# K projection by rows of the weights into five PSUM banks, in an encoder block on eight cores

## Chip, cores and metric

The kernel runs on the 8 cores of one Trainium2 chip, each with 128 of the 1024 rows of the sequence. Its time is in device microseconds (us) of the slowest core.

## The reference

One layer of a streaming encoder. A normalised input goes through one projection into six parts; a short gated convolution takes three of them, banded attention with eight heads the other three; both results, normalised in groups of 64, go through an output projection, and an MLP with a squared relu follows. In float32:

```
xn = rms_norm(x, norm_mix_g)
b, c, h, q, k, v = split(xn @ w_in)          # six parts of 512 columns
y_conv = b * (conv3(c * h, conv_w) + conv_b) # causal, depthwise, 3 taps
q, k = rms_norm(q, q_norm_g), rms_norm(k, k_norm_g)   # per head of 64
y_attn = band_attention(q, k, v, rel_bias)   # own chunk of 64 and 8 to the left
y = concat(group_norm(y_conv), group_norm(y_attn))
x = x + y @ w_out
out = x + (relu(rms_norm(x, norm_mlp_g) @ w_mlp_in) ** 2) @ w_mlp_out
```

## The kernel before

Every core computes its own tile of 128 rows and, for keys and values, the four tiles to its left, so K and V are projected for NS = 5 tiles (tile 0, OWN, is its own). TensorE (PE) multiplies in fp32r. For accuracy each operand is split into a high part (a rounded copy, by ScalarE) and a low part (the rest, by VectorE, DVE, or GpSimd, POOL), and each product is three matmuls of 128x512: high by high, low x by high w, high x by low w (lines 931 to 933). They sum up in a bank of PSUM, which has eight.

Weights come in groups of 1 MB (4 row blocks of 128, 512 columns), numbered in the order of use: K is groups 0 and 1, C 2 and 3, H 4 and 5, B 6 and 7, Q 8 and 9, V 10 and 11, the output projection 12 to 15, the MLP 16 to 47. SP issues the loads into seven slots (later ten) as the group that held a slot is used up; ScalarE makes the high part (`high`, one of four buffers), DVE the low part of the first three blocks and POOL that of the fourth (`low`). The first two groups come in eight blocks (`first_hi`, `first_low`).

x comes twice: transposed (`xT`), for the projections, and by rows (`xtok`), from which `stats` makes each row's norm factor, applied behind the projection. The transposed x is multiplied by the gains, split, and used as the stationary operand. Its loads are `X_UNITS`: half tiles (4 of 8 channel blocks) of tiles 0 and 1, then tiles 2, 3 and 4 whole. The multiplication by gains (`x_gain`) is DVE's for two of the seven and POOL's for the others.

The K projection goes tile by tile: tiles 0 and 1 by halves in turn (as weights arrive), then 2, 3 and 4. When a tile is done, its norm starts: ScalarE squares (`norm_square`), DVE sums by head (`norm_sum`), ScalarE takes the root (`deviation`), DVE scales (`norm_scale`, three instructions), PE transposes (`key_transposes`), ScalarE and DVE keep high and low half (`keep_high`, `keep_low`). These steps are written by hand between the others on each engine; tiles 0 and 1 are transposed inside the projections of tiles 3 and 4:

```
for t in range(2, NS):
    pe.wait_ge(s["x_lo"], t + 3)
    if t == NS - 1:
        pe.wait_ge(s["norm_done"], 1)
    for a in range(2):
        op = group(ps[:, K_BANK[t]], W_K + a, x_part(t, a), a == 0, a == 1, wait=False)
```

C, H, B and Q follow for the own tile (`simple`), C and H with two extra matmuls a block for the last two rows of the tile before (`xext`, four columns: two high, two low), which the convolution needs. DVE forms `u` = c·h and, by way of two small DMAs, `up` for the two rows of before (L773 to L782). SP shifts u by one and two rows, and POOL computes the convolution in seven instructions, the taps (L400, `tap`): two need only u, five the shifted rows. The last gives `y_done`. It is squared, summed, scaled (L568, L793) and transposed by PE between the two halves of V's third tile (`transposes(N_CONV, ...)`). Scores, softmax, values, output projection and MLP come behind.

## Time and profile before

| | |
|---|---|
| median of 3 runs | 243.88 us (242.45 to 244.47) |
| the profiled execution's own time | 241.0 us |
| its span, core 7 | 239.2 us |
| spans of cores 0 to 7 | 236.5, 239.1, 239.0, 239.0, 237.0, 235.9, 236.1, 239.2 us |
| granted TensorE clock of cores 0 to 7 | 0.986, 0.979, 0.986, 0.986, 1.0, 0.986, 0.986, 0.979 |
| busy: PE, weight load, DVE, ScalarE, POOL | 93%, 74%, 78%, 61%, 54% of the span |
| DMA | 60.5 MB, 253 GB/s over the span |

The span is from the first to the last instruction of the slowest core; 1.8 us of the execution's time lie around it. The clock is that which the chip granted to TensorE, 1 being 2.4 GHz and 0.5 being 1.2 GHz. A busy share is an average over stages with different limits. In a row of the timeline stand start and duration, the engine, the line of the kernel, the operation, what it writes and reads, and in brackets the idle time before it and what ended that. A PE row's duration overlaps that of the next; the distance of starts is the pace.

### The profile page before, as it was taken

What the parts mean: (1) busy time and instruction counts of PE and PEld (TensorE: products, weight loads), DVE (VectorE), ACT (ScalarE), POOL (GpSimd) and SP (SyncE); (2) the same over time, 40 slices, a digit from 0 to 9 for tenths busy, and PEclk for the clock granted to TensorE, in tenths of its full rate; (3) what the DMA queues carried; (4) which work ended last, traced back from release to release, by engine and by line L of the source; (5) the groups of instructions that cost most, each with busy time, mean ns of one, the idle gap of its engine ahead of it and who ended that gap; (6) DMA issues with size and microseconds to landing.
All of it is one profiled execution on the core that took longest, in us unless ns stands there. A gap on an engine that the chain in (4) does not pass through costs nothing.

```text
span 239.2 us, 2778 instructions; the slowest of 8 cores (235.9 to 239.2 us)
## 1 busy us (share of the span) xinstructions
PE 222.6 (93%) x1048; PEld 178.1 (74%) x1048; DVE 187.1 (78%) x191; ACT 145.4 (61%) x159; POOL 129.1 (54%) x64
## 2 busy tenths in 40 slices
PE   7569999999997699999999998999998999999994
PEld 7447888666775488888998766787877877778783
DVE  0659587899999617552774699999999999999962
ACT  2455979369972265737344387498766777768700
POOL 1123523147899991044700288559997657574630
PEclk9779999999999799999999999999999999999999
DMA  4999999999785934416776699999999999990002
GB/s 117 204 350 295 326 316 349 342 323 340 233 269 200 304 166 164 115 50 189 274 278 200 242 314 325 307 333 347 342 342 332 348 336 334 340 367 15 0 0 88
DMA packets 11748, 60.50 MB, mean 253 GB/s; under 512 B 1493, under 2 KB 1749, under 8 KB 5718
## 3 DMA queue, kind: packets, MB, share of 16 engines
q1 hardware_dynamic: 11590, 60.31, 75.7%
q8 instruction: 8, 0.13, 0.2%
q10 hardware_dynamic: 144, 0.01, 0.1%
q14 instruction: 6, 0.05, 0.1%
HBM read 59.26 MB, written 0.52 MB: 250 GB/s over the span
## 4 chain that ended last, share of the span: by engine, by line
PE 46%; DVE 21%; ACT 9%; POOL 6%; issue 6%; DMA 5%; SPq 5%; DVEq 0%; ACTq 0%; POOLq 0%
PE ps L931 13%; PE ps L933 12%; PE ps L932 12%; DVE wlo L668 8%; ACT whi L444 6%; DMA xraw<-xT 5%; DVE wlo_more L668 4%; PE ps L1043 4%; POOL wlo L396 3%; POOL t L400 3%; SPq L312 2%; DVE hid L902 2%; PE ps L1023 2%; PE ps L1034 2%; SPq L305 2%
## 5 line engine op out<-in xcount | busy, mean ns | idle before, releaser
L396 POOL TENSOR_TENSOR wlo<-raw,whi 128x512 fp32r<-128x512 f32 (+1 forms) x37 | 87.1, 2361 | 74.0 <-ACT whi L444 73.9
L444 ACT ACTIVATE whi<-raw 128x2048 fp32r<-128x2048 f32 (+1 forms) x45 | 75.2, 1685 | 15.2 <-PE ps L933 10.5
L668 DVE TENSOR_TENSOR wlo<-raw,whi 128x1536 fp32r<-128x1536 f32 x36 | 75.2, 2113 | 7.1 <-ACT whi L444 6.9
L931 PE MATMUL ps<-whi,xhi 128*128 128x512 f32 x112 | 47.0, 420 | 9.0 <-DVE wlo L662 5.1
L933 PE MATMUL ps<-wlo,xhi 128*128 128x512 f32 x112 | 45.5, 406 | 0.0
L932 PE MATMUL ps<-whi,xlo 128*128 128x512 f32 x112 | 45.3, 405 | 0.0
L931 PEld LDWEIGHTS ps<-whi,xhi 128*128 128x128 f32 x112 | 22.2, 198 | 17.1 <-issue 4.1
L931 PE MATMUL ps<-whi,hT 128*128 128x512 f32 x64 | 26.1, 407 | 2.6 <-DVE hT L878 1.4
L933 PEld LDWEIGHTS ps<-wlo,xhi 128*128 128x128 f32 x112 | 22.0, 196 | 5.0
L931 PE MATMUL ps<-whi,hidT 128*128 128x512 f32 x64 | 25.6, 400 | 0.0
L932 PEld LDWEIGHTS ps<-whi,xlo 128*128 128x128 f32 x112 | 22.3, 199 | 4.3
L932 PE MATMUL ps<-whi,hT 128*128 128x512 f32 x64 | 25.0, 391 | 0.0
L932 PE MATMUL ps<-whi,hidT 128*128 128x512 f32 x64 | 24.9, 390 | 0.0
L396 POOL TENSOR_TENSOR wlo_more<-raw_more,whi 128x512 fp32r<-128x512 f32 x9 | 19.8, 2203 | 4.8 <-ACT whi L444 4.8
L668 DVE TENSOR_TENSOR wlo_more<-raw_more,whi 128x1536 fp32r<-128x1536 f32 x9 | 21.7, 2440 | 0.0
L933 PE MATMUL ps<-wlo,hidT 128*128 128x512 f32 x52 | 20.3, 391 | 0.0
L405 POOL TENSOR_TENSOR xraw<-xraw,pv 128x1024 f32<-128x1024 f32 (+1 forms) x5 | 9.1, 1815 | 20.6 <-DMA xraw<-xT 20.6
L444 ACT ACTIVATE whi<-raw_more 128x2048 fp32r<-128x2048 f32 x9 | 17.1, 1913 | 2.8 <-PE ps L933 2.8
L931 PEld LDWEIGHTS ps<-whi,hT 128*128 128x128 f32 x64 | 12.0, 188 | 8.2 <-DVE hT L878 2.2
L933 PE MATMUL ps<-wlo,hT 128*128 128x512 f32 x40 | 15.6, 390 | 0.0
L931 PEld LDWEIGHTS ps<-whi,hidT 128*128 128x128 f32 x64 | 12.0, 188 | 2.5 <-DVE hidT L906 0.2
L932 PEld LDWEIGHTS ps<-whi,hidT 128*128 128x128 f32 x64 | 12.0, 188 | 2.3
(116 smaller groups left out, 333.2 us busy)
## 6 DMA issues: line engine op xcount, KB each, us to landing
raw<-w_all SPq DMA_DIRECT2D x37, 1024.0 KB, 10.0
raw_more<-w_all SPq DMA_DIRECT2D x9, 1024.0 KB, 9.4
bias<-bias SPq DMA_DIRECT2D x8, 320.0 KB, 3.5
raw<-w_all SPq DMA_DIRECT2D x8, 256.0 KB, 10.2
xback<-xtok SPq DMA_DIRECT2D x4, 512.0 KB, 13.7
xraw<-xT SPq DMA_DIRECT2D x3, 512.0 KB, 12.1
xraw<-xT SPq DMA_DIRECT2D x4, 256.0 KB, 8.4
cprm<-convp SPq DMA_DIRECT2D x1, 1024.0 KB, 7.6
```

Source lines behind the costliest of these rows:

```text
L305: sp.dma_start(xraw[:, t, k], xT[t][:, k]).then_inc(xT_in[n], 16)
L312: sp.dma_start(raw[:, n // GK, n % GK], w_all[n // GK][:, n % GK]).then_inc(first_in[n], 16)
L396: nc.gpsimd.tensor_tensor(low_of(g)[:, j], raw_of(g)[:, j], whi[:, g % NHI, j].bitcast(F32), ALU.subtract).then_inc(s["lo_p"], 1)
L400: nc.gpsimd.tensor_tensor(o[:, :], a, b, op).then_inc(s[sem], 1)
L405: nc.gpsimd.tensor_tensor(xraw[:, t, k], xraw[:, t, k], per_tile(pv[:, G_MIX + k.start:G_MIX + k.stop], k.stop - k.start), ALU.mult).then_ ...
L444: return act.activation(o, i, ACT.Copy, **kw)
L668: vec.tensor_tensor(low_of(g)[:, j], raw_of(g)[:, j], whi[:, g % NHI, j].bitcast(F32), ALU.subtract).then_inc(s["lo_v"], 1)
L902: vec.tensor_tensor(hid2[:, f % 2], hid[:, f % 2], hid[:, f % 2], ALU.mult).then_inc(s["hid_done"], 1)
L931: mm(o, lhs(0, j), hi_, start=start and j == 0, stop=False)
L932: mm(o, lhs(1, j), hi_, start=False, stop=False)
L933: last = mm(o, lhs(0, j), lo_, start=False, stop=stop and j == GK - 1)
L1043: op = mm(ps[:, O_BANK[n // HPART], o], pT[:, n % 2, j * P:(j + 1) * P], V[:, NS - 1 - j, n * HD:(n + 1) * HD], start=(j == 0), stop=(j == ...
```

## The change

K is projected by rows of the weights: for each of the eight blocks of 128 channels, all five tiles are multiplied with it, into five PSUM banks at once. x comes in eight pieces, one for each block, with the 640 rows of all tiles (320 KB), each followed by its 256 KB of weights. The gains are no longer a step of their own: ScalarE scales as it makes the high part, and DVE subtracts in one instruction with the scaling. POOL has no part in x. The tiles are finished together at the last block; norms, transposes and kept halves come behind it, inside C and H:

```diff
-WARM = 12
+WARM = 18
...
-        K_BANK = (0, 1, 2, 3, 0)
-        C_BANK, H_BANK, B_BANK, Q_BANK = 1, 2, 3, 0
+        K_BANK = (0, 1, 2, 3, 4)
+        C_BANK, H_BANK, B_BANK, Q_BANK = 5, 1, 2, 3
...
+            for k in range(KD):
+                x_unit(k)
+                first_weights(k)
+            for t in range(NS):
+                x_rows(t)
...
+                copy(xhi[:, k], xraw[:, k], scale=pv[:, G_MIX + k:G_MIX + k + 1]).then_inc(s["x_hi"], 1)
...
+                vec.scalar_tensor_tensor(xlo[:, k], xraw[:, k], pv[:, G_MIX + k:G_MIX + k + 1], xhi[:, k].bitcast(F32),
+                                         ALU.mult, ALU.subtract).then_inc(s["x_lo"], 1)
...
+            for k in range(KD):
+                half, j = k // GK, k % GK
+                pe.wait_ge(s["x_lo"], k + 1)
+                for t in range(NS):
+                    op = group(ps[:, K_BANK[t]], W_K + half, x_part(t, half), half == 0, half == 1,
+                               rows=range(j, j + 1), wait=t == 0)
...
+                pe.wait_ge(*wait)
+                for half in range(2):
+                    for r in range(2):
+                        op = group(ps[:, bank], g0 + half, x_part(OWN, half), half == 0, half == 1,
+                                   rows=range(2 * r, 2 * r + 2), ext=ext)
+                        if r == 0 and len(between) > half:
+                            key_transposes(between[half])
...
+            simple(C_BANK, W_C, (s["ext_sum"], 1), "c", (0, 1))
+            key_transposes(2)
+            simple(H_BANK, W_H, (s["norm_done"], 2), "h", (3, 4))
```

So key tiles 0 and 1 are transposed inside C, tile 2 behind it, 3 and 4 inside H. The extra rows of C and H now share one bank (eight columns of `xext`, the other part's four being zero), ScalarE copies them out, and three small DMAs and two additions of 512 columns replace one DMA and one addition of 1024. One part of y has a place of its own (`ygain`, `yT0`) instead of reusing that of x. The split of group 13 moves from the softmax stage to between q's norm and its kept halves.

DVE behind the K projection, before (L677 sums, L682 to L689 scale, L668 is `low`, L699 `keep_low`):

```order
L677 TENSOR_REDUCE nss<-nsq 128x8 [waits nsq_done]
L682 RECIPROCAL nrs<-nsd 128x8 [waits nsd_done]
L685 TENSOR_SCALAR nrs<-nrs,rx 128x8 [waits nrec_done]
L689 TENSOR_TENSOR nrm<-ps,nrs 128x512 [waits nrec_done]
L668 TENSOR_TENSOR wlo<-raw,whi 128x1536 [waits w_hi]
L699 TENSOR_TENSOR kS<-ps,kS 64x4x128 [waits tp_hi]
L699 TENSOR_TENSOR kS<-ps,kS 64x4x128
L668 TENSOR_TENSOR wlo<-raw,whi 128x1536 [waits w_hi]
```

This is the third tile's norm; those of the first two stand ahead, among the low parts of x. Now, from the split of C's first group on (L616 is `low`, L625 sums, L630 to L637 scale):

```order
L616 TENSOR_TENSOR wlo<-raw,whi 128x1536 [waits w_hi]
L625 TENSOR_REDUCE nss<-nsq 128x8 [waits nsq_done] x2
L630 RECIPROCAL nrs<-nsd 128x8 [waits nsd_done]
L633 TENSOR_SCALAR nrs<-nrs,rx 128x8 [waits nrec_done]
L637 TENSOR_TENSOR nrm<-ps,nrs 128x512 [waits nrec_done]
L616 TENSOR_TENSOR wlo<-raw,whi 128x1536 [waits w_hi]
L630 RECIPROCAL nrs<-nsd 128x8 [waits nsd_done]
L633 TENSOR_SCALAR nrs<-nrs,rx 128x8 [waits nrec_done]
L637 TENSOR_TENSOR nrm<-ps,nrs 128x512 [waits nrec_done]
```

The norms of tiles 0 and 1 stand behind C's first split, and none is ahead of the last low part of x.

DVE at the previous rows' sums, before (L780 and L782 make `up`):

```order
L668 TENSOR_TENSOR wlo<-raw,whi 128x1536 [waits w_hi]
L780 TENSOR_TENSOR ext<-ext,extl 2x1024 [waits ext_low]
L782 SCALAR_TENSOR_TENSOR up<-ext,rext 2x512 [waits ext_sum]
L668 TENSOR_TENSOR wlo<-raw,whi 128x1536 [waits w_hi] x2
L677 TENSOR_REDUCE nss<-nsq 128x8 [waits nsq_done]
```

and now, where the reduction begins the norm of q:

```order
L616 TENSOR_TENSOR wlo<-raw,whi 128x1536 [waits w_hi] x2
L713 TENSOR_TENSOR rext<-rext 2x1 [waits ext_ready]
L715 TENSOR_TENSOR ext<-ext,ext_89 2x512 [waits ext_low]
L716 TENSOR_TENSOR ext_89<-ext_89 2x512
L718 SCALAR_TENSOR_TENSOR up<-ext,rext,ext_89 2x512 [waits ext_sum]
L616 TENSOR_TENSOR wlo<-raw,whi 128x1536 [waits w_hi] x2
L625 TENSOR_REDUCE nss<-nsq 128x8 [waits nsq_done]
```

The splits of groups 10 and 11 stood behind `up`; now that of 10 is ahead of it, and 11 and 12 are between it and q's norm.

POOL, before (L396 is `low`, L400 `tap`):

```order
L396 TENSOR_TENSOR wlo<-raw,whi 128x512 [waits w_hi] x8
L400 TENSOR_TENSOR t_71<-u,cprm 128x512 [waits u_done,conv_in]
L400 TENSOR_TENSOR t_71<-t_71,cprm 128x512 [waits tap_done]
L396 TENSOR_TENSOR wlo<-raw,whi 128x512 [waits w_hi] x2
L400 TENSOR_TENSOR t_73<-us_69,cprm 128x512 [waits prev_in,shift_in]
```

and now:

```order
L378 TENSOR_TENSOR wlo<-raw,whi 128x512 [waits w_hi] x10
L382 TENSOR_TENSOR t_69<-u,cprm 128x512 [waits u_done,conv_in]
L382 TENSOR_TENSOR t_69<-t_69,cprm 128x512 [waits tap_done]
L382 TENSOR_TENSOR t_71<-us_67,cprm 128x512 [waits prev_in,shift_in]
```

The two V splits have moved ahead of the first tap.

## Rows read from the trace of the kernel before

**Rows 1.** Stages of core 7: length; busy us (instructions) by engine; clock, DMA share, GB/s

```profile
8.47:42.83 34.36, 31.89 (x128) 25.33 (x129) 24.76 (x37) 23.05 (x38) 11.92 (x7) 0.91 0.99 311
42.83:62.68 19.85, 19.85 (x93) 12.90 (x92) 17.16 (x22) 14.71 (x17) 9.43 (x5) 1.00 0.98 333
62.68:74.76 12.08, 11.24 (x50) 8.78 (x48) 12.01 (x10) 7.94 (x6) 12.08 (x4) 1.00 0.70 238
74.76:94.64 19.88, 16.91 (x72) 13.65 (x73) 11.14 (x14) 8.43 (x11) 15.55 (x10) 0.91 0.63 209
94.64:139.22 44.58, 43.77 (x267) 38.15 (x266) 26.58 (x52) 23.01 (x36) 12.85 (x5) 1.00 0.56 190
139.22:235.70 96.48, 94.05 (x420) 74.78 (x420) 92.38 (x54) 65.22 (x49) 66.58 (x30) 1.00 0.80 270
```

**Rows 2.** Timeline of DVE, ScalarE and PE in the K projection

```profile
5.65 0.69 DVE L652 TENSOR_TENSOR xraw<-xraw,pv 128x512 f32<-128x512 f32 x1 [4.64 <-DMA pv<-prm]
...
6.37 0.63 ACT L444 ACTIVATE xhi<-xraw 128x512 fp32r<-128x512 f32 x1 [3.92 <-DVE xraw L652]
...
8.47 0.76 PE L931 MATMUL ps<-whi,xhi 128*128 128x512 f32 x1 [2.73 <-DVE wlo L662]
...
14.54 0.50 PE L931 MATMUL ps<-whi,xhi 128*128 128x512 f32 x1 [2.32 <-DVE wlo L662]
...
17.34 0.63 PE L932 MATMUL ps<-whi,xlo 128*128 128x512 f32 x1
...
17.77 0.63 PE L933 MATMUL ps<-wlo,xhi 128*128 128x512 f32 x1
...
23.03 0.39 PE L932 MATMUL ps<-whi,xlo 128*128 128x512 f32 x1
...
28.95 0.39 PE L931 MATMUL ps<-whi,xhi 128*128 128x512 f32 x1
```

**Rows 3.** Timeline of PE from the first V tile on

```profile
74.76 0.47 PE L931 MATMUL ps<-whi,xhi 128*128 128x512 f32 x1 [0.84 <-DVE wlo L668]
...
80.05 0.79 PE L931 MATMUL ps<-whi,xhi 128*128 128x512 f32 x1 [2.97 <-POOL wlo L396]
...
85.41 0.48 PE L931 MATMUL ps<-whi,xhi 128*128 128x512 f32 x1
...
94.64 0.47 PE L931 MATMUL ps<-whi,xhi 128*128 128x512 f32 x1
```

**Rows 4.** Timeline of DVE, from the third key tile's norm to the convolution's scaling

```profile
41.79 0.68 DVE L699 TENSOR_TENSOR kS<-ps,kS 64x512 fp32r<-64x512 f32 x1
...
44.89 0.68 DVE L677 TENSOR_REDUCE nss<-nsq 128x8 f32<-128x512 f32 x1
...
45.93 0.20 DVE L682 RECIPROCAL nrs<-nsd 128x8 f32<-128x8 f32 x1 [0.37 <-ACT nsd L490]
...
46.44 0.69 DVE L689 TENSOR_TENSOR nrm<-ps,nrs 128x512 f32<-128x512 f32 x1
...
55.03 1.76 DVE L668 TENSOR_TENSOR wlo<-raw,whi 128x1536 fp32r<-128x1536 f32 x1 [0.41 <-ACT whi L444]
...
71.28 1.66 DVE L782 SCALAR_TENSOR_TENSOR up<-ext,rext 2x512 f32<-2x512 f32 x1
...
92.87 0.69 DVE L793 TENSOR_TENSOR t<-t,nrs 128x512 f32<-128x512 f32 x1
```

**Rows 5.** Timeline of POOL: splits (L396) and taps (L400)

```profile
38.06 1.28 POOL L396 TENSOR_TENSOR wlo<-raw,whi 128x512 fp32r<-128x512 f32 x1 [6.94 <-ACT whi L444]
...
55.08 2.87 POOL L396 TENSOR_TENSOR wlo<-raw,whi 128x512 fp32r<-128x512 f32 x1 [4.43 <-ACT whi L444]
...
61.99 10.41 POOL L396 TENSOR_TENSOR wlo<-raw,whi 128x512 fp32r<-128x512 f32 x3 [0.83 <-ACT whi L444]
...
72.36 5.06 POOL L400 TENSOR_TENSOR t<-u,cprm 128x512 f32<-128x512 f32 x1
...
88.16 1.29 POOL L400 TENSOR_TENSOR t<-t,bsb 128x512 f32<-128x512 f32 x1
```

More of the change, by code:

```diff
@@ L202, in build @@
         NFIRST = FIRST * GK
-        lower, upper, whole = slice(0, GK), slice(GK, KD), slice(0, KD)
-        X_UNITS = [(OWN, lower), (1, lower), (OWN, upper), (1, upper)] + [(t, whole) for t in range(2, NS)]
-        X_DVE = (0, 2)
-        X_HIGH = (0, 1, 2, 3, 4, 5, 6)
-        X_LOW_AT = {(OWN, 0): 1, (1, 0): 2, (OWN, 1): 3, (1, 1): 4}
-        X_POOL = [n for n in range(len(X_UNITS)) if n not in X_DVE]
         def lo_count(g, j):
@@ L321, in shift_rows @@
                 sp.wait_ge(s["ext_read"], 1)
-                sp.dma_start(extl[:, :], ext[2:4, :]).then_inc(s["ext_low"], 16)
+                for part in range(3):
+                    sp.dma_start(ext3[:, part], ext[2 * part + 2:2 * part + 4, :]).then_inc(s["ext_low"], 16)
                 sp.wait_ge(s["u_done"], 1)
@@ L400, in tap @@
                 nc.gpsimd.tensor_tensor(o[:, :], a, b, op).then_inc(s[sem], 1)
[L402 to L413 removed]
+            for g in range(FIRST, W_O):
                 low(g)
@@ L420, in _ @@
             tap(t0, t0[:, :], cprm[:, CBIAS], ALU.add)
-            for g in range(W_V, W_O):
-                low(g)
             pool.wait_ge(s["shift_in"], 64)
@@ L742, in _ @@
+            vec.tensor_copy(xext[:, :, 6:8], xlo[:, :, 2 * P - 2:2 * P].bitcast(F32)).then_inc(s["ext_sum"], 1)
+            for t in range(NS):
+                x_norm(t)
+            low(2)
             norm_sum(0, nsq[:, 0])
-            x_norm(1)
-            x_low(5)
+            norm_sum(1, nsq[:, 1])
             norm_scale(0)
-            x_norm(2)
-            norm_sum(1, nsq[:, 1])
-            x_low(6)
+            low(3)
             norm_scale(1)
-            x_norm(3)
-            x_norm(4)
@@ L843, in _ @@
             scores(2)
-            low(13)
             keep_probs(1)
@@ L919, in _, with group @@
             mm = nc.tensor.matmul
-            def group(o, g, lhs, start, stop, rows=range(GK), ext_out=None, wait=True):
+            def group(o, g, lhs, start, stop, rows=range(GK), ext=None, wait=True):
                 for j in rows:
@@ L943, in x_part @@
             def x_part(t, half):
-                return lambda part, j: (xhi, xlo)[part][:, t, half * GK + j]
+                return lambda part, j: (xhi, xlo)[part][:, half * GK + j, t * P:(t + 1) * P]
             def transposes(n, src):
@@ L963, in _ @@
             for _ in range(WARM):
-                mm(ps[:, HX_BANK, 0:P], V[:, 0, 0:P], V[:, 0, 0:P], start=True, stop=True)
+                mm(ps[:, WARM_BANK, 0:P], V[:, 0, 0:P], V[:, 0, 0:P], start=True, stop=True)
             pe.wait_ge(s["ident_set"], 2)
-            for half in range(2):
-                for t in (OWN, 1):
-                    pe.wait_ge(s["x_lo"], X_LOW_AT[t, half])
-                    op = group(ps[:, K_BANK[t]], W_K + half, x_part(t, half), half == 0, half == 1)
-                    if half == 1:
-                        op.then_inc(s["proj_done"], 1)
@@ L973, in _ @@
-            for t in range(2, NS):
-                pe.wait_ge(s["x_lo"], t + 3)
-                if t == NS - 1:
-                    pe.wait_ge(s["norm_done"], 1)
-                for a in range(2):
-                    op = group(ps[:, K_BANK[t]], W_K + a, x_part(t, a), a == 0, a == 1, wait=False)
-                    if a == 1:
-                        op.then_inc(s["proj_done"], 1)
-                    else:
-                        if t == NS - 1:
-                            used(op)
-                        if t >= 3:
-                            key_transposes(t - 3)
@@ L987, in simple @@
-            def simple(bank, g0, wait, ext_bank=None, between=None):
-                pe.wait_ge(*wait)
-                ext_out = None if ext_bank is None else ps[0:4, ext_bank]
-                used(group(ps[:, bank], g0, x_part(OWN, 0), True, False, ext_out=ext_out))
-                if between is not None:
-                    between()
-                group(ps[:, bank], g0 + 1, x_part(OWN, 1), False, True, ext_out=ext_out).then_inc(s["proj_done"], 1)
-            pe.wait_ge(s["ext_sum"], 1)
@@ new lines, in simple @@
+            def simple(bank, g0, wait, ext=None, between=()):
+                pe.wait_ge(*wait)
+                for half in range(2):
[4 more added lines that the diff above has]
+                            key_transposes(between[half])
+                    if half == 0:
+                        used(op)
+                op.then_inc(s["proj_done"], 1)
@@ L1206 @@
         xtok = np.ascontiguousarray(np.stack(tiles))
-        xT = np.ascontiguousarray(np.stack([t.reshape(P, KD, P).transpose(2, 1, 0) for t in tiles]))
+        xT = np.ascontiguousarray(xtok.reshape(NS * P, KD, P).transpose(1, 2, 0))
         bias = rows.copy()
```

215 lines of the change are left out of this document (78 added, 137 removed).

## The prediction

> **What bounds the kernel now.** I read the busy time by stage first, then PE's timeline at the seams of the stages, then DVE's and POOL's. The table of stages [rows 1] has six: K projection (8.47 to 42.83), C and H (to 62.68), B and Q (to 74.76), V up to the transposes of the convolution (to 94.64), the rest of attention and the output projection (to 139.22), the MLP. The reader is to see that PE is full in the second and nearly full in the last two, and loses 2.5 us of 34.4 in the first and 3.0 us of 19.9 in the fourth, both at a granted clock of 0.91, so that its busy time there is stretched too. PE sets the end: what counts is where it waits or runs slow.
>
> At the start [rows 2] the first projection matmul begins at 8.47, PE still stands before 14.54, and up to about 18 the starts are 0.43 apart. From 23.03 to 28.95 there are 26 starts, 0.228 each: the pace of a 128x512 matmul at full clock. The second stage has 80 matmuls, 18.2 us at that pace, and three transposed key tiles, so a tile costs 0.54. By these the first stage, with 120 matmuls and two tiles, would be 28.4; it takes 34.4, so 6.0 us are lost.
>
> In V [rows 3] PE waits at 74.76 for a DVE split and at 80.05 for POOL's part of the first V group. POOL's rows [rows 5] say why: that group stands behind two convolution taps, the first of them 5.06 us.
>
> **The change, part by part.** I work on core 7's profiled execution (span 239.2, its own time 241.0, 2.9 below the median of 243.88) and carry the difference to the median.
>
> *K projection: -5.8 us.* Each piece brings 128 channels of all five tiles (320 KB) and 256 KB of weights, and feeds 15 matmuls, 3.4 us at full clock. ScalarE spends on a piece about 0.77 (0.63 scaled from 512 to 640 columns [rows 2]) and 0.63, DVE some 1.5; both are under 3.4, so PE paces the stage once data is there. The first matmul: the gains land at 5.65 [rows 2]; then an x split, a weight split and DVE's low part, 0.8 + 0.6 + 0.7 and some 0.2 between, is 8.0. All 120 take 27.4. For a late third piece or for one spell at the low clock I add 1.6, which is eight matmuls at 0.43 in place of 0.23. Bounds of that addition: 0 and 4.5. C then starts at 37.0 instead of 42.83. The six more warm-up products lie in the wait for the gains and cost nothing; without that cover (gains 3 us earlier) they would cost some 2 us.
>
> *C and H: +2.9.* Here the change gives back. Before, when C starts, the norms of three K tiles are done or in work and two tiles are transposed, because tiles finish one by one. Now all five finish together, with the last piece. The norm of a tile costs DVE 0.6 for the sum and 1.2 from reciprocal to product, the kept low half 1.4, a split 1.75 [rows 4]. When C starts DVE is behind the old order by two scalings, one whole norm and one kept half: 1.2 + 1.2 + 1.8 + 1.4 = 5.6 us. PE feels it three times: the third key transposes wait for the first kept half (about 0.4), the fourth for the second (0.4), H's second half for its split (1.1). Two more transposed tiles fall here, 1.1. Rounded, 19.85 becomes 22.8. Bounds: +1.1 (no wait) and +5.
>
> *B, Q, first V tile: -2.7.* From 62.68 to 85.41 PE takes 22.7 [rows 1, 3]. Three projections of 24 matmuls and one tile are 16.9. POOL no longer puts taps ahead of the V splits, and DVE makes the low part of the first V group ahead of the previous rows' sums, so both old waits go (with the matmuls that then ran at 0.43). What is late next: the update of the previous rows ended 30.1 after C's start [rows 4]; 5.6 later is 35.7, and the split of the second V group stands behind it: 37.5 to 38, where PE wants it at 36.4. Then come one more split and the norm of q, moved behind it: ready at about 42.2, where PE arrives at 40.6. Together 3.1 of new waiting: 20.0. Bounds of the stretch: 16.9 and 22.5.
>
> *V up to the convolution's transposes: +1.8.* From 85.41 to 94.64 is 9.2 without waits. Now the taps decide. POOL's last V split ends about 36 after C's start; two DVE splits then hold it out until 40; seven taps of about 1.3 follow [rows 5], with one more DVE split among them: 50.3. The square, the sum and the scaling take 2.9 (before, 4.1 from the end of the last tap to 93.56, with kept halves of q in between [rows 4, 5]). PE goes on at 53.7 after C's start, 11.0 after the second V tile's. Bounds: 9.2 and 13.
>
> How POOL is held out is a matter of rows [rows 4, 5]: its split at 55.08, begun with a 1.76 us DVE split, takes 2.87, one alone 1.28; three of them beside DVE took 10.41. The Trainium skill's page SBUF — State Buffer, section Who interferes with whom, says that a DVE instruction with two inputs in SBUF and a GpSimd instruction that reads SBUF shut each other out for a whole instruction. By that rule the two durations add up, and the trace agrees (1.1 left after 1.76); if both only slowed a little, the last term would be near 0.
>
> *At nothing.* The softmax stage has one split less on ScalarE and on DVE, but PE is busy 43.77 of 44.58 there [rows 1]. In the MLP, PE has 94.05 of 96.48 and DVE 92.38; buffers come free by PE's progress, so the loads move with it. The previous rows' products through eight PSUM rows: as many matmuls (32); three small DMAs and a copy on ScalarE in place of one DMA and a DVE copy. Behind them on SP stands the load of group 13, not split until after Q; price without that cover, 2 us. The other places of the y tiles move only memory.
>
> Sum: -5.8 + 2.9 - 2.7 + 1.8 = -3.8. 241.0 becomes 237.2, and 243.9 becomes 240.1. All the good bounds together would be -12, all the bad ones +6; they don't go together, since a later K projection gives loads and splits time.
>
> **Rivals.** (a) DVE and POOL keep up better. For it: in the second stage DVE is busy 17.16 of 19.85 [rows 1], so 2.7 of its lag can be caught up. Against it: between 62.68 and 74.76 it has 12.01 of 12.08. With 1.0 of waiting in C and H, 1.0 up to the second V tile and 0.5 at the convolution, the terms are -5.8, +2.1, -4.8 and +0.5: -8.0, time 235.9.
>
> (b) The start eats the gain. Before, PE stood until 14.54 with the same bytes cut otherwise. If pieces two to four each come 0.8 late and PE falls to the low clock twice (1.6 each) beyond what is in the sum, C starts at 41 and the gain is about 0: 243.9.
>
> (c) Slower: the norm queue itself. Five norms and kept halves go back and forth between ScalarE and DVE, and ScalarE's splits, for which PE waits, stand between them. If each of these ten steps costs 0.5 more than laid out, DVE's lag is 10.6 in place of 5.6, q and the taps come 5 later, and PE restarts twice at 0.43 as it did at 80.05 [rows 3], 1.6 each: +8.2 on -3.8, 248.3. It decides from a lag of about 9.
>
> (d) The front moves and the end does not: the loads of the last stages decide (DMA share 0.80 in the MLP [rows 1]), and the gain is lost there: 243.9. Against it: that share is an average over a stage of which PE and not a load fills 97%.
>
> **How the numbers follow.** Forecast 0.60 (own range 238.3 to 242), (a) 0.14, (b) 0.12, (c) 0.07, (d) 0.07. About 1%, 2.4 us, is what a measurement of this kernel can tell from no change. Faster by more: 0.50 of the forecast's 0.60 and all of (a), 0.64. Within: the forecast's other 0.10 less a little for (c), (b) and (d), 0.28. Slower: 0.08. The range leaves out half of (a) and (c): 236.3 to 243.8.
>
> **What would show it.** First projection matmul near 8.0 and C's first near 37; PE idle about 0.4 us at the third and fourth key transposes and 1 before H's second half; no wait of PE for POOL at the first V tile, but one for DVE's split in it and one for the norm of q; seven taps in a row behind ten splits on POOL, and PE waiting for the scaled convolution. The stretch from 94.64 to the end of the span, 144.6 us, must stay: if it is over 146, (d) holds. If C starts later than 39.5 the first term is wrong; if DVE's update of the previous rows ends later than 38 after C's start, the second; if PE's gap at the convolution's transposes is over 4 us, the last.

## The result, and the profile after

The changed kernel takes 250.03 us in the median of four executions (245.32, 247.65, 252.4, 254.2), the kernel before 243.16 (242.37 to 244.47). The ratio, 1.0143 (95 % interval 1.0074 to 1.0212), is that of the first two. It is slower, and outside the range of the forecast (240.1, 236.3 to 243.8).

In this profiled execution cores 2 to 5 ran at a lowered clock, as some cores did in 23 of 36 executions of the kernels here that have the new K loop and in 7 of 103 of the others (one chip, where all did, left out); why stays open, and I read the other cores (called undisturbed) and give no ratio where too few executions were free of it. Cores 0, 1, 6 and 7:

```profile
core 0: 240.0 us, clock 0.986
core 1: 244.2 us, clock 0.979
...
core 6: 240.7 us, clock 0.971
core 7: 237.7 us, clock 0.985
```

Core 7 by stages, the columns as in [rows 1]: K projection and the wait for C; C and H; B and Q; V up to the convolution's transposes; rest of attention and output projection; MLP:

```profile
8.20:37.20 29.00, 27.61 (x120) 22.35 (x121) 13.72 (x26) 19.63 (x32) 1.85 (x1) 1.00 0.99 324
37.20:61.00 23.80, 21.41 (x100) 13.63 (x101) 22.66 (x33) 18.77 (x25) 8.91 (x6) 1.00 0.94 340
61.00:72.00 11.00, 11.00 (x50) 9.05 (x50) 10.89 (x8) 10.39 (x7) 7.90 (x5) 1.00 0.60 165
72.00:93.20 21.20, 17.70 (x72) 14.15 (x71) 17.66 (x19) 9.11 (x12) 15.02 (x10) 0.84 0.64 232
93.20:137.70 44.50, 43.74 (x267) 38.17 (x265) 24.80 (x51) 21.29 (x36) 10.00 (x4) 1.00 0.59 198
137.70:237.70 100.00, 94.27 (x420) 74.77 (x420) 93.30 (x56) 65.28 (x49) 66.26 (x30) 1.00 0.77 261
```

Against [rows 1] the first stage is 5.4 us shorter, the second 4.0 longer, the third 1.1 shorter and the fourth 1.3 longer. But core 7 is the best of the eight. What the slowest undisturbed core does is seen on PE of core 1, at the seam between K and C:

```profile
35.99 0.39 PE L868 MATMUL ps<-wlo,xhi 128*128 128x512 f32 x1
42.43 0.76 PE L866 MATMUL ps<-whi,xhi 128*128 128x512 f32 x1 [6.05 <-DVE wlo L616]
```

K's last matmul starts at 35.99, C's first at 42.43: PE stands for 6.05 us, and comes back at the slow pace (the next starts are 0.43 apart, where full clock has 0.23). The row names DVE's low part of C's weights, but DVE only passes a wait on. ScalarE of the same core:

```profile
36.26 0.29 ACT L440 ACTIVATE sdx<-ssx,eps 128x1 f32<-128x1 f32 x1
38.59 1.91 ACT L413 ACTIVATE whi<-raw 128x2048 fp32r<-128x2048 f32 x1 [2.04 <-DMA raw<-w_all]
```

ScalarE waits for the load of C's first group until 38.59; its split takes 1.91, DVE's 1.76 more. On core 7 the same split starts at 33.35, and C at 37.20:

```profile
33.35 1.92 ACT L413 ACTIVATE whi<-raw 128x2048 fp32r<-128x2048 f32 x1 [1.82 <-DMA raw<-w_all]
```

PE's marks, read from the timelines (us; K ends: start of its last matmul; the convolution's transposes: the matmul behind them):

| core, kernel | K ends | C | H | B | second V tile | convolution's transposes | end |
|---|---|---|---|---|---|---|---|
| 1, before | 43.5 | 43.7 | 53.8 | 63.5 | 85.3 | 94.5 | 239.1 |
| 7, before | 42.6 | 42.8 | 52.9 | 62.7 | 85.4 | 94.6 | 239.2 |
| 1, after | 36.0 | 42.4 | 55.4 | 66.2 | 89.2 | 99.7 | 244.2 |
| 7, after | 35.4 | 37.2 | 49.4 | 61.0 | 84.0 | 93.2 | 237.7 |

On all undisturbed cores K ends at 35.2 to 36.0, some 7.5 to 8.3 us earlier than on core 1 before, but C starts at 37.2 to 42.4. From C to the convolution's transposes the changed kernel takes 56.0 us on core 7 (51.8 before) and 57.3 on core 1 (50.8 before). So the loss has two parts: the time won in K is waited away in part, on core 1 nearly all of it, and what follows is 4.2 us longer on core 7 and 6.5 on core 1.

Why the load is late is in the rates. Windows of core 1, the columns as in [rows 1]:

```profile
0.00:10.00 10.00, 8.02 (x41) 7.69 (x42) 2.33 (x5) 4.03 (x5) 0.70 (x6) 1.00 0.70 191
10.00:20.00 10.00, 10.00 (x46) 8.28 (x45) 4.80 (x7) 4.12 (x7) 0.00 (x0) 1.00 0.93 194
20.00:30.00 10.00, 10.00 (x46) 8.29 (x45) 5.70 (x13) 7.06 (x12) 0.00 (x0) 1.00 1.03 348
```

Between 10 and 20 us the DMA engines are busy for 0.93 of the time and move 194 GB/s; ten us later they are as busy and move 348. Seven of the eight cores had 178 to 223 GB/s there, core 7 had 309. In the kernel before it was 273 to 375 on all eight. Over the first 20 us that is 4.2 MB on average against 5.0. Core 7 is no single case: in this trace and in those of the five kernels below with the same opening pieces, 13 of 48 cores moved 285 to 320 GB/s there and the other 35 moved 150 to 234.

The later waits on PE of core 7, three behind C and one in V (those that have an idle time in PE's timeline):

```profile
49.02 0.63 PE L889 MATMUL ps<-ident,nrm 128*128 128x128 f32 x4 [1.43 <-DVE kS L647]
52.26 0.63 PE L889 MATMUL ps<-ident,nrm 128*128 128x128 f32 x4 [0.29 <-DVE kS L647]
55.87 0.50 PE L866 MATMUL ps<-whi,xhi 128*128 128x512 f32 x1 [0.67 <-DVE wlo L616]
...
78.33 0.80 PE L866 MATMUL ps<-whi,xhi 128*128 128x512 f32 x1 [3.50 <-DVE wlo L616]
```

The first three are those that the forecast named (third and fourth key transposes, H's second half). The fourth is the split of the second V group, 3.50 us and then matmuls at the slow pace. On DVE, what stands ahead of that split:

```profile
66.64 4.84 DVE L616 TENSOR_TENSOR wlo<-raw,whi 128x1536 fp32r<-128x1536 f32 x2
71.40 1.24 DVE L713 TENSOR_TENSOR rext<-rext 2x1 f32<-2x1 f32 x1
72.58 0.67 DVE L715 TENSOR_TENSOR ext<-ext,ext 2x512 f32<-2x512 f32 x1
73.18 1.77 DVE L716 TENSOR_TENSOR ext<-ext 2x512 f32<-2x512 f32 x1
74.98 1.63 DVE L718 SCALAR_TENSOR_TENSOR up<-ext,rext,ext 2x512 f32<-2x512 f32 x1
76.54 3.41 DVE L616 TENSOR_TENSOR wlo<-raw,whi 128x1536 fp32r<-128x1536 f32 x2
```

A square of 2x1 values takes 1.24 us, and the two additions over 2x512 values 0.67 and 1.77. In the kernel before the same square took 0.14, and the one addition over 2x1024 values 2.31:

```profile
67.19 0.14 DVE L777 TENSOR_TENSOR rext<-rext 2x1 f32<-2x1 f32 x1
67.27 1.74 DVE L668 TENSOR_TENSOR wlo<-raw,whi 128x1536 fp32r<-128x1536 f32 x1
68.93 2.31 DVE L780 TENSOR_TENSOR ext<-ext,extl 2x1024 f32<-2x1024 f32 x1
```

POOL works beside the changed kernel's:

```profile
65.39 7.24 POOL L378 TENSOR_TENSOR wlo<-raw,whi 128x512 fp32r<-128x512 f32 x3 [1.12 <-ACT whi L413]
72.59 1.80 POOL L382 TENSOR_TENSOR t<-u,cprm 128x512 f32<-128x512 f32 x1
74.48 1.59 POOL L382 TENSOR_TENSOR t<-t,cprm 128x512 f32<-128x512 f32 x1
79.11 1.99 POOL L382 TENSOR_TENSOR t<-us,cprm 128x512 f32<-128x512 f32 x1 [3.04 <-DMA us<-up]
...
86.66 1.30 POOL L382 TENSOR_TENSOR t<-t,bsb 128x512 f32<-128x512 f32 x1
```

DVE's square begins before POOL's three splits end (72.63) and ends just then; the second addition (73.18 to 74.95) spans the end of the tap at 72.59 to 74.39. So here the two engines take turns, instruction by instruction: the square and the second addition last about as long as what was left of POOL's split and tap. That they shut each other out for whole instructions is the rule of the Trainium skill that the forecast cited (SBUF — State Buffer, Who interferes with whom); this trace agrees again.

### The profile page after: what moved, and what is told of

Same layout as the page of the kernel before. It is cut to its first block, busy times and chain, and to the rows that moved or that the text cites. A ratio compares the mean times of both kernels' runs of the same rounds, so it can differ in the third digit from the quotient of the medians.

```text
span 252.4 us, 2804 instructions; the slowest of 8 cores (237.7 to 252.4 us)
## 1 busy us (share of the span) xinstructions
PE 240.3 (95%) x1060; PEld 195.8 (78%) x1060; DVE 185.4 (73%) x192; ACT 148.1 (59%) x161; POOL 106.8 (42%) x59
## 4 chain that ended last, share of the span: by engine, by line
PE 53%; DVE 24%; SPq 8%; DMA 7%; ACT 3%; issue 3%; DVEq 0%; ACTq 0%
PE ps L866 15%; PE ps L867 14%; PE ps L868 14%; DVE wlo L616 12%; DMA raw<-w_all 7%; PE ps L972 4%; SPq L304 4%; ACT whi L413 3%; SPq L297 3%; DVE kS L647 3%; PE ps L963 2%; PE ps L952 2%; DVE hid L837 1%; DVE nrm L637 1%; DVE nrs L633 1%
## 5 line engine op out<-in xcount | busy, mean ns | idle before, releaser
L378 POOL TENSOR_TENSOR wlo<-raw,whi 128x512 fp32r<-128x512 f32 (+1 forms) x37 | 75.7, 2053 | 126.0 <-ACT whi L413 125.8
L616 DVE TENSOR_TENSOR wlo<-raw,whi 128x1536 fp32r<-128x1536 f32 x36 | 79.0, 2219 | 9.6 <-ACT whi L413 9.4
L866 PE MATMUL ps<-whi,xhi 128*128 128x512 f32 x112 | 49.8, 445 | 5.5 <-DVE wlo L616 3.7
L867 PE MATMUL ps<-whi,xlo 128*128 128x512 f32 x112 | 48.7, 434 | 0.0
L868 PE MATMUL ps<-wlo,xhi 128*128 128x512 f32 x112 | 48.6, 434 | 0.0
L866 PEld LDWEIGHTS ps<-whi,xhi 128*128 128x128 f32 x112 | 24.5, 219 | 12.4 <-issue 7.9
L868 PEld LDWEIGHTS ps<-wlo,xhi 128*128 128x128 f32 x112 | 24.5, 219 | 5.1
L616 DVE TENSOR_TENSOR wlo_more<-raw_more,whi 128x1536 fp32r<-128x1536 f32 x9 | 21.6, 2436 | 0.0
L866 PEld LDWEIGHTS ps<-whi,hT 128*128 128x128 f32 x64 | 12.7, 199 | 5.7 <-DVE wlo_more L616 1.5
L744 DVE COPY pT<-ps 128x640 f32<-128x640 f32 x8 | 6.6, 824 | 11.8 <-PE ps L963 11.8
L867 PEld LDWEIGHTS ps<-whi,hT 128*128 128x128 f32 x64 | 12.8, 199 | 2.3
L866 PEld LDWEIGHTS ps<-whi,hidT 128*128 128x128 f32 x64 | 12.2, 190 | 2.5 <-DVE hidT L841 0.2
```

Of the source, the lines that this page charges most:

```text
L378: nc.gpsimd.tensor_tensor(low_of(g)[:, j], raw_of(g)[:, j], whi[:, g % NHI, j].bitcast(F32), ALU.subtract).then_inc(s["lo_p"], 1)
L616: vec.tensor_tensor(low_of(g)[:, j], raw_of(g)[:, j], whi[:, g % NHI, j].bitcast(F32), ALU.subtract).then_inc(s["lo_v"], 1)
L744: vec.tensor_copy(pT[:, n % 2], psf[:, PT0:PT0 + BANDW]).then_inc(s["pt_read"], 1)
L866: mm(o, lhs(0, j), hi_, start=start and j == 0, stop=False)
L867: mm(o, lhs(1, j), hi_, start=False, stop=False)
L868: last = mm(o, lhs(0, j), lo_, start=False, stop=stop and j == GK - 1)
```

## The experiments

Each kernel is compared with the kernel before on the same chip; starts and ends are those of the undisturbed cores of its profile.

### Is it the place of C's load in the queue?

a_load_first: the changed kernel, with C's first load and its splits ahead of x by rows and its statistics.

```diff
+            sp.dma_start(raw_of(W_C), w_all[W_C]).then_inc(w_in[slot(W_C)], 16)
             for t in range(NS):
                 x_rows(t)
-            for g in range(FIRST, NG):
+            for g in range(FIRST + 1, NG):
...
+            high(2)
             for t in range(NS):
                 stats(t)
-            high(2)
...
+            low(2)
             for t in range(NS):
                 x_norm(t)
-            low(2)
```

> The changed kernel, with the load and both splits of C's first weight group ahead of the five row loads of x and their statistics. Theory L (C starts late because its first weights are the last of 8.1 MB in SP's queue): C starts within 0.5 us of the end of the K projection, about 35.8 us, on every core, in place of 37.2 to 42.4; the time falls by 2 to 6 us against the changed kernel, to 241 to 243. Theory N (the norm queue decides, not the load): C starts earlier, but PE stands for as much more at the key transposes, since the norms now end later; C's start to the convolution's transposes grows from 56 to 59 or more, and the time stays near 246.

Measured: 244.80 us in its undisturbed execution, beside 243.17 (the ratio, 1.0125 with 1.0026 to 1.0224, rests on this one and on one whose cores 4 and 5 ran at a clock of 0.88). So the 241 to 243 of theory L did not come. C starts 0.2 us after K's last matmul on every undisturbed core (35.1 to 36.8), and the time is lost one step later. PE and ScalarE of core 0:

```profile
44.29 1.12 PE L890 MATMUL ps<-ident,nrm 128*128 128x128 f32 x4 [5.67 <-DVE nrm L638]
```

```profile
38.41 1.06 ACT L436 ACTIVATE junk<-xback 128x1024 f32<-128x1024 f32 x1 [0.76 <-DMA xback<-xtok]
...
43.44 1.91 ACT L414 ACTIVATE whi<-raw 128x2048 fp32r<-128x2048 f32 x1 [0.56 <-DMA raw<-w_all]
```

Now the last rows of x land at 38.4 and C's second group at 43.4; from C to H it is 12.4 to 19.0 us (12.2 to 13.1 in the changed kernel), and from C to the convolution's transposes over 59 on five of the six undisturbed cores. That is the number of theory N, but by these rows ScalarE stands for two loads, and not for norms. The order in the queue only chooses who waits: the first 9 MB come too late as a whole.

### Is it the six more warm-up products?

b_warm18 is the kernel before with WARM = 18, a_warm12 the changed kernel with WARM = 12.

> The kernel before with 18 warm-up products in place of 12. If the steady start of the changed kernel comes from the warm-up, the first matmuls of K run at the high clock and K ends 1.5 to 3 us earlier. If it comes from the pieces of x, which never let PE stand, the waits for the fourth weight block remain, the clock falls again behind them, and C's start stays at 40 to 43 us and the time within 1 us of before.

> The changed kernel with 12 warm-up products in place of 18. If the warm-up matters, PE's first K matmuls start 0.43 us apart and the K projection ends 1.6 us or more later than in the changed kernel (35.6); if not, it ends within 0.5 us of that.

b_warm18: ratio 0.9983 (0.9957 to 1.0009), C at 39.2 to 44.3. a_warm12, a single execution: 246.06 us beside 243.17, a clock of 0.74 to 1.00 at 10 to 20 us (1.00 on the undisturbed cores of the changed kernel), K's last matmul at 36.3 to 39.0 in place of 35.2 to 36.0, C at 36.8 to 43.5. The products show no cost in either and are worth 1 to 3 us in the new K loop, but do not move C on the slowest cores.

### Fewer bytes, longer rows, shorter rows

a_no_rows leaves out four of the five loads of x by rows (2 MB; the statistics are taken of the own tile five times). a_no_rows_tiles does in addition the last two blocks of K tile by tile, so that the first norms start sooner:

```diff
-            for t in range(NS):
-                x_rows(t)
+            x_rows(OWN)
...
-            for k in range(KD):
+            for k in range(KD - 2):
...
+            pe.wait_ge(s["x_lo"], KD)
+            for t in range(NS):
+                group(ps[:, K_BANK[t]], W_K + 1, x_part(t, 1), False, True, rows=range(2, 4),
+                      wait=t == 0).then_inc(s["proj_done"], 1)
```

a_pairs brings pieces three to eight and their weight blocks in pairs, in rows of 5120 and 4096 bytes (for that it stores x otherwise, so that a piece is no longer one contiguous stretch but 2.5 or 5 KB out of every 20), and b_short_rows cuts the 512 KB loads of the kernel before into rows of 2048 bytes:

```diff
+            def x_pair(k):
+                sp.dma_start(xraw[:, k:k + 2], xT[:, k:k + 2]).then_inc(xT_in[k], 16)
...
+            def weight_pair(n):
+                sp.dma_start(raw[:, n // GK, n % GK:n % GK + 2], w_all[n // GK][:, n % GK:n % GK + 2]).then_inc(first_in[n], 16)
...
-        xT = np.ascontiguousarray(xtok.reshape(NS * P, KD, P).transpose(1, 2, 0))
+        xT = np.ascontiguousarray(xtok.reshape(NS * P, KD, P).transpose(2, 1, 0))
```

```diff
-                sp.dma_start(xraw[:, t, k], xT[t][:, k]).then_inc(xT_in[n], 16)
+                parts = (k,) if n < 4 else (lower, upper)
+                for part in parts:
+                    sp.dma_start(xraw[:, t, part], xT[t][:, part]).then_inc(xT_in[n], 16)
```

> The changed kernel without the row loads of tiles 1 to 4 (2 MB of the 8.1 MB ahead of C's first split); their norm factors are taken from tile 0's rows. Theory L (loads bound the front): C starts within 0.3 us of K's end on all cores, at 35 to 36, and C's start to H's is 12.2 on all; the slowest core ends at 236.5 to 238.5. If the loads were only part of it, cores would still differ by several us at C's start.

> As a_no_rows, and the last two weight blocks of K are multiplied tile by tile, so that tiles end 1.4 us apart in place of 0.7. Theory N (norms and kept halves that all begin at K's end put DVE behind, and PE waits for it): the first norm begins 2.7 us earlier, C's start to B's falls from 23.8 by 1 to 2 us, and the wait before the second V group's split (3.7 us) by about as much. Rival (DVE's later load is what counts): C to B falls under 0.5 us or the wait at V grows by what C and H gain, and the convolution's transposes come no earlier than in a_no_rows.

> The changed kernel with pieces 3 to 8 of x and of the first weights loaded two at a time: rows of 5120 and 4096 bytes in place of 2560 and 2048, the same bytes. Theory P (the short rows cost bandwidth in the first 20 us, where seven cores of the changed kernel moved 178 to 223 GB/s from 10 to 20 us and the kernel before 273 to 375): from 10 to 20 us most cores reach 270 GB/s or more, C's first weights land some 3 us earlier and C starts within 1.5 us of K's end (35 to 36) on most cores. Theory H (all cores ask for the same blocks at the same time, or the memory itself limits): the rates stay near 200 and C's start stays between 37 and 43.

> The kernel before with the whole x tiles and the row loads each cut into two loads of half rows, 2048 bytes in place of 4096, the same bytes in the same order. Theory P (short rows cost bandwidth early): cores move 200 to 240 GB/s from 10 to 20 us in place of 273 to 375, and C starts 1 to 3 us later than 39.5 to 43.7. Theory H (the order and the shared blocks, not the row length): rates stay at 270 or more and C's start stays.

a_no_rows: C at 35.4 to 39.7, up to 3.7 us behind K's end, where theory L had 0.3; ends at 235.0 to 240.1; the rate at 10 to 20 us still is 150 to 317 GB/s. Fewer bytes behind the pieces do not make the pieces come faster. a_no_rows_tiles: 240.70 us in its undisturbed execution (the kernel before: 243.67; a_no_rows has no undisturbed execution); C to B takes 22.4 to 23.9 (22.3 to 23.9 in a_no_rows), and from C to the convolution's transposes it is 55.3 to 55.9 (54.1 to 57.3): an earlier first norm shows no gain. That it is DVE's later load that counts fits this, but is not shown by it. a_pairs: 229 to 358 GB/s, on five of the eight cores only 229 to 241, C at 36.3 to 37.8, ends at 236.8 to 239.1 (237.7 to 244.2 after): most of the late start is gone. b_short_rows: 249 to 322 GB/s, where b_v_order_ext (below), with uncut loads on the same chip, moved 256 to 336; rows of 2048 bytes as such are not slow. a_pairs changed four things at once: the rows' length, the number of transfers, how x lies and how the weight blocks are read. The next test takes the last alone.

### How the first weights lie in HBM

Each of the eight first weight blocks is 2 KB out of every 8 KB of a group. a_contig_w stores each block as one piece of 256 KB; size, order and number of the transfers stay.

```diff
-                    sp.dma_start(raw[:, n // GK, n % GK], w_all[n // GK][:, n % GK]).then_inc(first_in[n], 16)
+                    block = bass.AP(w_all.tensor, n * P * HALF, [[HALF, P], [1, HALF]])
+                    sp.dma_start(raw[:, n // GK, n % GK], block).then_inc(first_in[n], 16)
...
+    for g in range(FIRST):
+        w_all[g] = w_all[g].transpose(1, 0, 2).reshape(w_all[g].shape)
```

> The changed kernel with one change of layout: each of the eight first blocks of the K weights lies contiguous in HBM (256 KB), where it was 2 KB out of every 8 KB. The transfers have the same size, order and number. Theory S (the eight strided weight transfers are what moves slowly beside the contiguous pieces of x: in the changed kernel the rates at 10-20 us are 178-223 GB/s on seven cores): rates of at least 270 GB/s at 10-20 us, the weights of C's group land 2 to 5 us sooner, C starts within 1 us of the last K matmul on undisturbed cores (36-38 us), these cores end at 234-239 us, and the median comes to 238-243 us. Rival N (the slow stretch is the number of transfers or whatever else, not how the weights lie): rates stay at 180-230 GB/s, C's starts stay at 37-42.4 us, the time at 245 us or more.

> The same kernel as a_contig_w, for an undisturbed ratio, which its first run didn't give (five of six runs were disturbed; the one that was not had 239.28 us, its undisturbed cores end at 235.1-238.1). Theory S: 238-240 us, ratio 0.978-0.992, where the changed kernel had 1.0143 (1.0074-1.0212). Rival N: 1.00 or above.

a_contig_w: 308 to 318 GB/s at 10 to 20 us on all eight cores, C at 34.9 to 36.2, ends at 235.1 to 238.1; its one undisturbed execution took 239.28 us. The same kernel again, a_contig_again: 239.86 us, ratio 0.9852 (0.9812 to 0.9892). Its core 1, the windows as above:

```profile
0.00:10.00 10.00, 8.95 (x51) 8.32 (x51) 2.75 (x6) 4.10 (x5) 0.70 (x6) 1.00 0.80 191
10.00:20.00 10.00, 9.71 (x43) 7.80 (x42) 7.29 (x10) 7.27 (x10) 0.00 (x0) 1.00 1.01 321
20.00:30.00 10.00, 10.00 (x45) 8.26 (x45) 3.27 (x13) 7.75 (x15) 0.00 (x0) 1.00 0.99 330
```

194 GB/s became 321, and the wait for C on the same core fell from 6.05 to 1.80 us; the waits behind it are the old ones:

```profile
36.51 0.47 PE L867 MATMUL ps<-whi,xhi 128*128 128x512 f32 x1 [1.80 <-DVE wlo L617]
48.32 0.63 PE L890 MATMUL ps<-ident,nrm 128*128 128x128 f32 x4 [1.43 <-DVE kS L648]
...
77.64 0.50 PE L867 MATMUL ps<-whi,xhi 128*128 128x512 f32 x1 [3.49 <-DVE wlo L617]
82.57 0.87 PE L890 MATMUL ps<-ident,nrm 128*128 128x128 f32 x4 [1.87 <-DVE nrm L638]
```

The packets show it by transfer. Between 10 and 20 us a weight packet of 2048 bytes took 174 to 232 ns in the mean on the seven slow cores of the changed kernel and 118 on core 7, a packet of x (2560 bytes) 115 to 136 on all eight. In a_contig_again they took 100 to 105 and 124 to 142: only the weights' packets became shorter.

How the weight blocks lie is the cause of the late loads. With it mended, the kernel that was 1.4 % slower is 1.5 % faster than the one before; each ratio is against the kernel before on its own chip, and no run has the changed kernel in both layouts on one chip.

> The kernel before with the contiguous K weights alone. Theory S2 (the two edits of b_v_order_contig act in different stretches and add up; it had 0.9797, the order of the V splits alone 0.992): ratio 0.985-0.991, C 1 to 2 us sooner, B to the convolution's transposes as in the kernel before. Rival: what b_v_order_contig won came from the order once C is earlier; then the ratio is 0.993-1.0.

b_contig, the same layout in the kernel before: 240.86 us, ratio 0.9891 (0.9852 to 0.993), C at 40.5 to 41.8 where it was 39.5 to 43.7. On that chip the change under study is therefore worth 1.0 us once both have the layout (239.86 beside 240.86); with intervals of 0.4 % on both sides that is not told from nothing.

### DVE and POOL in V

a_up_late moves DVE's split of the second V group ahead of the sums for the previous rows; a_pairs_no_sums is a_pairs without the two additions L715 and L716, so that it leaves out the previous rows' correction.

```diff
             low(10)
+            low(11)
             dve.wait_ge(s["ext_ready"], 16)
...
-            low(11)
             low(12)
```

```diff
-            vec.tensor_tensor(ext[0:2, :], ext[0:2, :], ext3[:, 0], ALU.add).then_inc(s["ext_sum"], 1)
-            vec.tensor_tensor(ext3[:, 1], ext3[:, 1], ext3[:, 2], ALU.add).then_inc(s["ext_sum"], 1)
```

> The changed kernel with DVE's split of the second V group ahead of the previous rows' sums. If the order is at fault, PE's wait before that group (3.7 us, and matmuls at 0.43 behind it) goes and the second V tile starts 3 us or more earlier after B's start than 22.9. If DVE's total work, with POOL's turns at the shared port, is at fault, that wait goes but q's norm ends no earlier (22 after B's start), PE stands there instead, and the second V tile starts within 1 us of where it did.

> a_pairs without the two additions that join the high and low products of the previous rows (so two rows of the convolution lack their low parts). Theory D (DVE's queue, with a turn of POOL at the shared port ahead of each of these short instructions, makes the 3.7 us wait before the second V group): the additions go, 0.6 + 1.8 us in the changed kernel, the wait falls to about 1.3, and C's start to the second V tile's falls from 46.5 to 44.1. Rival (the split of group 11 waits for ScalarE or a load): the wait stays over 3 us.

a_up_late: the wait of 3.50 in V is gone, and PE of core 7 waits 5.50 for the norm of q:

```profile
86.83 1.12 PE L889 MATMUL ps<-ident,nrm 128*128 128x128 f32 x4 [5.50 <-DVE nrm L637]
```

From C to the second V tile it takes 46.6 us, 46.8 in the changed kernel, and to the convolution's transposes 57.4 to 58.3 on the eight cores, where the changed kernel has 55.7 to 57.3: the order moves the wait, and makes what follows rather longer. That the amount of DVE's work, with POOL's turns, decides is what the next run bears out. a_pairs_no_sums took 247.83 us beside 253.28 of the kernel before on its chip, without a ratio. The first half of the first V tile takes 3.2 us where it took 6.4 with the 3.50 of waiting, and from C to the second V tile it is 44.1 to 44.2 on cores 0 to 3, whose clock was 0.94 to 0.95, where a_pairs has 46.5 to 46.8 on its undisturbed cores: two additions of 2x512 values were worth at least 2.3 us.

### The kernel before, put in order

b_v_order takes two pieces of the change into the kernel before: POOL's V splits ahead of the taps, and DVE's low part of the first V group ahead of the previous rows' sums.

```diff
-            for g in range(FIRST, W_V):
+            for g in range(FIRST, W_O):
                 low(g)
...
-            for g in range(W_V, W_O):
-                low(g)
...
             low(9)
+            low(10)
             dve.wait_ge(s["ext_low"], 16)
...
-            low(10)
             low(11)
```

b_v_order_ext (and its second run, b_v_order_ext2) copies the extension rows out of PSUM on ScalarE besides; b_v_order_contig and b_v_order_ext_contig add the contiguous first weights.

```diff
-            vec.tensor_copy(ext[:, :], psf[0:4, CX_BANK * HALF:(HX_BANK + 1) * HALF]).then_inc(s["ext_read"], 1)
...
+            act.wait_ge(s["proj_done"], PD_H)
+            copy(ext[:, :], psf[0:4, CX_BANK * HALF:(HX_BANK + 1) * HALF]).then_inc(s["ext_read"], 1)
             high(9)
```

> The kernel before, with only the V part's order of the change: POOL's two V splits ahead of the taps, and DVE's split of the first V group ahead of the previous rows' sums. Theory D (this part of the change is good by itself, and DVE's lag of 5.6 us after the joined norms is what spoils it in the changed kernel): PE's waits at the first V tile (1.0 and 3.1 us in before) shrink to under 2 together, the matmuls behind them run at full clock, and the time is 2 to 4 us lower than before. Rival (the waits only move, to the second V group's split, the norm of q or the taps): PE waits for over 3 us at one of those places and the time is within 1 us of before.

> b_v_order, and ScalarE in place of DVE copies the previous rows out of PSUM (as in the change; DVE's copy takes 1.20 us). Theory D (DVE's work between C and the q norm, with POOL shut out by it, sets when PE can go on): every DVE split behind the copy, POOL's splits and the taps come about 1.2 us earlier; PE's waits at the eighth group or the first V tile (1.6 to 2.4 us) and before the convolution's transposes (1.8 to 2.1) shrink by about 1 us in sum, and the time is 0.5 to 1.5 us under b_v_order's, 240.5 to 241.3. Rival (ScalarE's copy delays the next weight split by as much): no difference to b_v_order within 0.3 us.

> A second run of b_v_order_ext, whose first was disturbed: b_v_order, and the copy of the extension rows out of PSUM on ScalarE, where it stood on VectorE. If VectorE's and POOL's work decides B to V (theory D), half a microsecond goes beside b_v_order: ratio 0.985-0.992. If ScalarE's high halves decide there, ratio as b_v_order or above, 0.992-0.998.

> The kernel before with the order of the V splits of b_v_order and with the contiguous K weights of a_contig_w. Theory S: the transfers of the first 35 us move faster, so C, which waits for the fourth weight block and the next loads in the kernel before (39.5-43.7 us), starts 1 to 3 us sooner, and the median is 238.5-241.0 us, ratio 0.98-0.99. Rival N: as b_v_order, ratio 0.992 (0.988 to 0.996).

> All three edits on the kernel before: order of the V splits, extension rows copied by ScalarE, contiguous K weights. If they add up (0.9884 for the first two, about 0.988 for the weights): ratio 0.975-0.981, 236.5-238.5 us. If the copy on ScalarE gives nothing beside the earlier C: as b_v_order_contig, 0.9797 (0.974-0.985).

| kernel | us (median) | ratio (95 % interval) |
|---|---|---|
| b_v_order | 241.83 | 0.992 (0.988 to 0.9959) |
| b_v_order_ext | 252.67 (before: 253.28) | none |
| b_v_order_ext2 | 240.55 | 0.9884 (0.9841 to 0.9927) |
| b_v_order_contig | 237.54 | 0.9797 (0.9743 to 0.9851) |
| b_v_order_ext_contig | 239.97 | 0.982 (0.9768 to 0.9873) |
| a_contig_again | 239.86 | 0.9852 (0.9812 to 0.9892) |

The lowest is b_v_order_contig, 2.0 % under the kernel before, though its interval overlaps those of b_v_order_ext_contig and a_contig_again. Order (0.8 %) and layout (1.1 %) add up. The copy on ScalarE adds nothing that the intervals show. The order alone gives 0.8 % or 1.3 us between the medians, less than the 2 to 4 us expected: on core 7 the 2.97 us for POOL in V [rows 3] are gone, but PE waits for POOL in Q's second half and for the scaled convolution instead:

```profile
69.19 0.50 PE L929 MATMUL ps<-whi,xhi 128*128 128x512 f32 x1 [1.58 <-POOL wlo L396]
89.47 0.66 PE L953 MATMUL ps<-ident,t 128*128 128x128 f32 x4 [1.77 <-DVE t L791]
```

## Why the prediction was wrong

**K projection, -5.8: this step failed.** Its working holds for the projection: on core 7 the first matmul comes at 8.20 (8.0 forecast), 120 in a row at 0.23, the last at 35.42, the allowance of 1.6 not used. What failed is the sentence that C then starts. It counts PE and takes the loads for granted ("PE paces the stage once data is there"); the load of C's first group was never laid out in time, though it is the last of some 8 MB on SP. That load was split at 33.35 on core 7 and at 38.59 on core 1. C came at 37.20 on one and 42.4 on the other, where the slowest core counts: 1.3 us gained in place of 5.8. The prediction's own sign for this, C later than 39.5, is there on cores 0, 1 and 6. Rival (b) had the place right and the mechanism wrong: the pieces fed PE without a gap. (Its own terms, 2.4 for late pieces and 3.2 for the low clock, would put C at 42.6 and not at 41.)

**Why the loads are late:** the prediction says nothing of their rate. The runs show that it is the eight strided weight blocks: 178 to 223 GB/s on seven cores with them strided, 303 to 321 on eight with them contiguous (a_contig_again).

**C and H, +2.9: measured +4.0** (19.85 became 23.8 on core 7). Mechanism and places are right; the first of the three waits is 1.43 and not 0.4, the others 0.29 and 0.67 for 0.4 and 1.1, and PE's own busy time grew by 1.6 where 1.1 was laid out. DVE's lag is as forecast, too. The last instruction of the fifth norm's scaling starts 9.7 behind C's start before and 15.5 behind it now, 5.8 later (5.6 forecast). Before, then after the change:

```profile
52.51 0.69 DVE L689 TENSOR_TENSOR nrm<-ps,nrs 128x512 f32<-128x512 f32 x1
...
52.65 0.69 DVE L637 TENSOR_TENSOR nrm<-ps,nrs 128x512 f32<-128x512 f32 x1
```

**B, Q, first V tile, -2.7: measured +0.3** (22.7 became 23.0). This term was mis-sized. Both old waits went, as told. The new one at the second V group was laid out at about 1.5 and is 3.50 and a slow spell; the other new one, 1.6 for the norm of q, is not there on core 7. The update of the previous rows (`up`) ended 30.1 after C's start before, should end at 35.7 and ends at 39.4, beyond the 38 that the prediction gave as a sign (for its term of C and H, where the lag was still as forecast). The 3.7 between are in DVE's rows. The forecast adds 5.6 to the old end and leaves out that the split of group 10 now stands ahead of the update (1.75); the two splits ahead of it take 4.84 beside POOL, where two took 3.48; the square takes 1.1 more; up to u the lag is 6.1 and not 5.6, the moved splits not counted; in return DVE's copy of 1.20 is gone. The two additions are not dearer (2.44) than the one that they replace (2.31).

**V to the convolution, +1.8: measured 0** (9.2). PE comes to the second V tile 4 us later after C's start than laid out (46.8, not 42.8), so POOL's taps, which end at 87.96 (50.8 after C's start, 50.3 forecast), are done in time. The last two terms miss in opposite ways and for one reason.

**The rest, 0: right**, 144.5 from the transposes to the end, as before. Rival (d) is out. Rival (c), the queue of norms, is there in the places that it names, but from C to the convolution core 7 takes 2.2 us more than forecast (56.0, not 53.8), where (c) would have added 8.2, and the larger excess is in the B, Q, V term, behind the norms.

On core 1 the span grew from 239.1 to 244.2, where the forecast took 3.8 off. Of these 8.9 us the K term has 4.5. Nearly all the rest lies between C and the convolution: +6.5 in place of +2.0, that is 4.0 in C and H, 1.1 up to the second V tile and 1.4 behind it, where the matmuls start 0.43 apart after a wait of 1.89 for the norm of q.

With the loads in time (a_contig_again) C starts at 35.6 to 37.5, where the forecast had it, and the time is 239.86 where 240.1 was forecast. That does not mend the forecast: it was one of this change with its strided loads. The nearness is also in part luck: from C to the convolution this kernel takes 55.7 to 57.3, 1.9 to 3.5 more than forecast, and its profiled execution, 240.59, is only 0.4 under the 241.0 that the forecast set out from, which was a fast execution of the kernel before.

## What to carry to other kernels

When a change makes an engine reach a stage sooner, lay out that stage's load by bytes in the queue and the rate of that stretch, on the slowest core, before its gain is counted. Ask of each transfer in the opening how its rows lie in HBM; a block that is read as small parts of larger rows can be stored as one piece. Where a sum carries a lag over to a later instruction, add what the new order puts ahead of that instruction. Price a small DVE instruction beside a busy POOL with what may be left of POOL's own (1.1 us here, for 2x1 values as for 2x512).

## What was not expected of the hardware

These strided reads keep the DMA engines busy and move less: 0.93 busy at 194 GB/s on core 1, 1.01 at 321 with the same size, order and number of transfers, once what was 2 KB in every 8 KB is contiguous. It is no rule for strided reads as such: in a_pairs x was strided as well, and the rates rose. The issues of core 1's first 40 us say the same: the median time from a weight block's issue to its landing,

```profile
raw<-w_all SPq DMA_DIRECT2D x8, 256.0 KB, 11.6
```

in the changed kernel, and in a_contig_again:

```profile
raw<-w_all SPq DMA_DIRECT2D x8, 256.0 KB, 8.9
```

The Trainium skill's page DMA: Bandwidth & Descriptors, section Latency and other measured facts, reports copies between HBM tensors slowed by row pitches of 2 MiB and more and advises to pad the pitch or to lay tiles out contiguously; here the pitch is 8 KB, and laying the blocks out contiguously helped. Why the kernel before, with the same strided blocks, still moved 273 to 375 GB/s at 10 to 20 us (205 to 360 in other runs with its opening, 290 to 363 with the blocks contiguous), and why 13 of 48 cores escaped, stays open: b_contig shows that the blocks cost it 1.1 % as well.

On DVE a square of 2x1 values took 1.24 us (0.14 in the kernel before) and an addition of 2x512 values 0.67 or 1.77, by what POOL had running.
